# Products of ones in three waits of TensorE, ahead of and inside the first attention block

## The edit

Two helpers issue n products of a 128 x 128 tile of ones with itself, in float32, one into PSUM bank 3 and one into bank 7. They are called 56 times ahead of the first projection, 20 times ahead of its third pair of blocks, and 16 times ahead of the first transposes. The wait for the tile of ones moves to the front. One modulation piece moves from ahead of `scores(2)` to behind it. The old definition of `keep_on`, used by later layer norms, moves up unchanged.

```diff
+    def keep_on(n):
+
+        for _ in range(n):
+            mm(PS[:, 3, 0:P], m.ONES, m.ONES, True, True)
+
+    def keep_on_spare(n):
+
+        for _ in range(n):
+            mm(PS[:, 7, 0:P], m.ONES, m.ONES, True, True)
+
...
     for j in range(2):
         ada_piece(E_PIECES[j], PS[:, 6, j:j + 1])
+    pe.wait_ge(s.ones, 1)
+    keep_on(56)
     for p in range(3):
+        if p == 2:
+            keep_on_spare(20)
         for part in QKV_PARTS[p]:
             columns(p, part)
         if p == 0:
             ada_piece(E_PIECES[2], PS[:, 6, 2:3])
     pe.wait_ge(s.t2, KT)
-    pe.wait_ge(s.ones, 1)
     columns(3, "C")
...
     rotate(4)
-    for j in range(2):
-        ada_piece(E_PIECES[3 + j], PS[:, 2, j:j + 1])
+    ada_piece(E_PIECES[3], PS[:, 2, 0:1])
     scores(2)
+    ada_piece(E_PIECES[4], PS[:, 2, 1:2])
+    keep_on(16)
     attend(0)
     attend(1)
```

More of the change, by code:

```diff
@@ L631, in tensor_program @@
         ins.then_inc(s.used, 1)
-    def keep_on(n):
-        for _ in range(n):
-            mm(PS[:, 3, 0:P], m.ONES, m.ONES, True, True)
     def layer_norm(r, between=()):
```

## What the kernel has to compute

```python
def first_block(x, c, ada_w, ...):                 # x: 1 x 256 x 1024, c: 1 x 1024
    shift, scale, gate = ada_modulation(c, ada_w[0, 0], ada_b[0, 0])   # silu(c) @ w + b, in three parts
    h = x * (1.0 + scale) + shift
    y = windowed_gqa(h, attn_w_in[0], attn_w_out[0], attn_sinks[0])
    x = layer_norm(DN_ALPHA * x + (1.0 + gate) * y, ln_g[0, 0], ln_b[0, 0])
    ...

def windowed_gqa(h, w_in, w_out, sinks):           # 8 query heads, 2 key/value heads, head size 128
    q, k, v = split(h @ w_in)                      # 1024 x 1536
    q, k = partial_rope(q), partial_rope(k)
    probs = softmax(mask(q @ k.T) with sinks)
    return (probs @ v) @ w_out
```

## The kernel as it stood

| | |
|---|---|
| three runs | 1360.96, 1365.72, 1366.62 us; median 1365.72 us |
| span of the profiled execution | 1360.7 us |
| TensorE busy | 1288.1 us, 95% of the span |
| VectorE, ScalarE busy | 1023.7 us (75%), 708.4 us (52%) |
| chain that ended last | TensorE 72%, VectorE 17%, DMA 5%, ScalarE 3% |
| HBM read | 305.82 MB, mean 226 GB/s |

### One profiled run, no edit

How to read it: one execution, slowest core, us unless ns; L and a number is a source line. 1 busy time by engine, 2 the same in 40 slices (tenths; PEclk the granted TensorE clock), 3 DMA queues, 4 the chain that set the end, 5 groups by cost and what they waited for, 6 DMA issues and landing times.

```text
span 1360.7 us, 20143 instructions
## 1 busy us (share of the span) xinstructions
PE 1288.1 (95%) x7900; PEld 1150.5 (85%) x7900; DVE 1023.7 (75%) x1461; ACT 708.4 (52%) x978; POOL 0.4 (0%) x5
## 2 busy tenths in 40 slices
PE   6988999999999999999999899998899999999996
PEld 6867899999878888999998688988788878878775
DVE  5785777877668997788887848775768679688695
ACT  3452455553468854544454544332557557566564
POOL 0000000000000000000000000000000000000000
PEclk9989999999999999999999899999899999999999
DMA  8838786777386766758671622220458869788782
GB/s 340 327 122 304 295 319 237 292 263 263 117 331 222 260 210 264 272 190 300 241 263 42 241 99 79 92 74 1 174 174 309 307 227 349 250 295 300 243 285 86
DMA packets 82687, 308.18 MB, mean 226 GB/s; under 512 B 9313, under 2 KB 9569, under 8 KB 81825
## 3 DMA queue, kind: packets, MB, share of 16 engines
q1 hardware_dynamic: 80352, 292.59, 60.4%
q10 hardware_dynamic: 2240, 14.31, 2.7%
HBM read 305.82 MB, written 1.05 MB: 226 GB/s over the span
## 4 chain that ended last, share of the span: by engine, by line
PE 72%; DVE 17%; DMA 5%; ACT 3%; issue 2%; ACTq 0%; DVEq 0%; SPq 0%
PE ps L468 71%; DMA ring<-stream 5%; DVE junk L427 3%; DVE w_low L427 2%; DVE ti L427 1%; ACT w_high L427 1%; DVE hsc L427 1%; DVE rs L427 1%; DVE sc L427 1%; PE ps L1137 1%; DVE t_two L427 1%; DVE sm L427 1%; DVE y_experts L427 1%; DVE x_low L427 1%; DVE y L427 0%
## 5 line engine op out<-in xcount | busy, mean ns | idle before, releaser
L427 DVE TENSOR_TENSOR w_low<-ring,w_high 128x1024 fp32r<-128x1024 f32 x368 | 442.6, 1223 | 137.0 <-ACT w_high L427 134.4
L427 ACT ACTIVATE w_high<-ring 128x1024 fp32r<-128x1024 f32 x368 | 386.3, 1059 | 301.6 <-PE ps L468 178.7
L468 PE MATMUL ps<-x_high,w_high 128*128 128x256 f32 (+1 forms) x816 | 239.8, 294 | 17.8 <-DVE x_low L427 11.0
L468 PE MATMUL ps<-x_high,w_low 128*128 128x256 f32 (+1 forms) x816 | 236.2, 289 | 0.0
L468 PE MATMUL ps<-x_low,w_high 128*128 128x256 f32 (+1 forms) x816 | 235.8, 289 | 0.0
L427 DVE CUSTOM_DVE_ANT_0 junk<-ring,cond 128x1024 f32<-128x1024 f32 x139 | 167.8, 1224 | 34.8 <-DMA ring<-stream 23.7
L468 PEld LDWEIGHTS ps<-x_high,w_high 128*128 128x128 f32 x816 | 155.9, 191 | 25.8 <-DVE w_low L427 11.1
L468 PEld LDWEIGHTS ps<-x_low,w_high 128*128 128x128 f32 x816 | 156.4, 192 | 1.7
L468 PEld LDWEIGHTS ps<-x_high,w_low 128*128 128x128 f32 x816 | 155.4, 190 | 1.7
L468 PE MATMUL ps<-h_high,w_high 128*128 128x256 f32 x512 | 145.1, 283 | 6.4 <-DVE h_low L427 4.4
L468 PE MATMUL ps<-h_high,w_low 128*128 128x256 f32 x512 | 144.8, 283 | 0.0
(11 more groups left out here) (324 smaller groups left out, 1936.0 us busy)
## 6 DMA issues: line engine op xcount, KB each, us to landing
ring<-stream SPq DMA_DIRECT2D x364, 512.0 KB, 5.2
ring<-moe SPq DMA_DIRECT2D x192, 512.0 KB, 4.9
gw<-gw ACTq DMA_DIRECT2D x1, 3840.0 KB, 16.0
tab_two<-tab ACTq DMA_DIRECT2D x1, 2824.0 KB, 14.1
cond<-cvec ACTq DMA_DIRECT2D x2, 512.0 KB, 5.7
x<-xT ACTq DMA_DIRECT2D x1, 1024.0 KB, 11.7
ctx_first<-ctxT ACTq DMA_DIRECT2D x1, 1024.0 KB, 4.7
ctx<-ctxT ACTq DMA_DIRECT2D x1, 1024.0 KB, 4.8
```

Source lines behind the costliest of these rows:

```text
L427: return op(*a, **k).then_inc(self.sem, by)
L468: return pe.matmul(out, stationary, moving, start=start, stop=stop, skip_group_check=True)
```

## Forecast, written ahead of the run

The prediction put TensorE on the chain of waits, its delay passing into the ring load behind it. Terms of +4.4, +1.0 and nothing made +5.4 us on 1365.7 us: 1371 us, eight in ten between 1364 and 1377 us.

## Measured

The edit cost 0.86% of the run time.

| | before | after |
|---|---|---|
| median, four runs each | 1366.17 us | 1377.73 us |
| lowest to highest | 1360.96 to 1367.07 us | 1377.26 to 1378.58 us |
| ratio, 95% interval | | 1.0086 [1.0064, 1.0108] |
| span of the profiled execution | 1360.7 us | 1376.0 us |
| TensorE busy | 1288.1 us | 1311.8 us |

The kernel is slower by 0.86%, 8.7 to 14.8 us by the interval. The profiled execution of before is among its fastest, so the 15.3 us between the two spans overstate the change; the ratio is the measure.

The account below looks back on a forecast made before the run.

Parts of the forecast that it names:

- the last place: Ahead of the first transposes: 16 products and a moved piece push them perhaps 1.5 us, clock returns 0.7 us; counted as nothing.
- First wait: Ahead of the first projection: 56 products last 14.0 us against 8.2 us idle, less 1.4 us of clock, +4.4 us.
- the clock gain: Avoiding the low clock at the opening of the first projection and of the third pair wins 1.4 us each.
- Second wait: Ahead of the third pair: 20 products take 4.5 us against 2.05 us idle, less 1.4 us of clock, +1.0 us.
- the first two terms: Ahead of the first projection and the third pair: +4.4 us and +1.0 us, together +5.4 us.
- the third: Ahead of the first transposes: nothing counted, as VectorE has its own work while they are pushed by perhaps 1.5 us.
- The route through the ring: After the first projection: TensorE's delay passes through a slot freed late into the 3.80 us ring load issued at 32.41 us.
- the other side: If loads ran ahead of TensorE and gaps absorbed its late start, clock gains and the transposes' 0.7 us stay: 1362 us.

## Review

### Why the prediction was wrong

**The main cause.** The loss of 0.86%, about 11.7 us, comes for the larger part from the last of the three places, ahead of the first transposes. With the moved modulation piece and the 16 products there alone, the kernel was 8.1 us slower (4.1 to 12.0; 6.2 us by the medians). With the 56 and 20 products of the first two waits alone it was 3.1 us slower (0.8 to 5.6; 2.8 us by the medians). Together that is 11.2 us. The two intervals overlap a little; the trace of the change has the same order, 6.5 us in the last place and 5.3 us ahead of it.

**The step that failed: the last place was counted as nothing.** The prediction had the piece and the 16 products push the first transposes by perhaps 1.5 us, gave 0.7 us back for the faster clock, and let VectorE's other work hide the rest. In the trace the transposes are 8.5 us late (93.94 us against 80.15 us, less the 5.26 us by which all that comes before is late). The 1.5 us had no working behind it: at the prediction's own 0.22 to 0.25 us for a product, the price at the full clock, the 16 alone come to 3.5 to 4.0 us. Two things were missed. First, moving the piece freed no time. The scores that it had stood ahead of wait in their middle for VectorE's rotation of the last heads, and they end at the same moment in both traces once the shift is taken off (79.99 and 79.98 us). The piece had lain in a wait of its own, and now its 3.4 us lie on the path. Second, this stretch runs at the low clock. The granted clock is 0.50 from 79 to 92 us, behind modulation products with one moving column and ahead of 1.75 us of idle time inside the scores, and the 16 products took 5.8 us. VectorE hid little: of the 8.5 us, 0.74 us go off for the shorter transposes and 1.33 us for its slack, and 6.46 us are left, by which its third pass over the scores is late.

**Each half of that place costs by itself.** With the piece moved alone the kernel was 3.6 us slower (1.4 to 5.7; only 1.1 us by the medians), with the 16 products alone 2.3 us (0.4 to 4.1; 2.1 us by the medians). In the second, pieces in their old place, the products took 4.86 us, and the sum of the same terms (4.34 late, 0.74 and 1.33 off) gives the 2.3 us measured.

**First wait: right in kind, and near in size, in part by luck.** The prediction had 56 products last 14.0 us in a gap of 8.2 us, and 4.4 us of loss left after the clock gain. They took 15.4 us in the trace of the change and 14.2 us with the first two waits alone, and the first projection started 6.4 us late, not 5.8 us. The clock gave 1.35 us back in the first pair, as forecast. Another 0.67 us came back because a late TensorE no longer waits for weights inside the second pair (0.37 us of idle time before), which the prediction had not counted. So at the end of the second pair it was 4.4 us late (46.13 against 41.72 us).

**Second wait: right as a term of the sum.** 20 products were to take 4.5 us and cost 1.0 us net. They took 4.6 us, and the delay grew from 4.4 us to 6.7 us at the start of the third pair (50.51 against 43.77 us). The clock gain is there: the pair's products follow by 0.12 us, where it had been 0.21 us, and from there to the first pass over the scores it is 1.5 us less. At that pass the trace is 5.26 us late; 5.4 us had been forecast.

**But 5.4 us was read off one early trace.** In three other traces without the products of the first two waits that pass starts 0.5 to 1.2 us later than in the one the forecast used, as the weight piece ahead of the third pair's activations reached ScalarE at 40.6 to 41.2 us and not at 40.06 us. Against the mean of the four, the two traces with 56 and 20 products are 4.0 us late on the mean. So the first two terms were somewhat too large, the third far too small, and the sum came out at 1371 us, with a range that ended at 1377 us, under the 1377.7 us measured.

**The route through the ring was real, but the 20 products hid it.** The prediction sent the delay through a freed slot into a load. The next two weight pieces did reach ScalarE 4.6 and 5.4 us later, and the activations of the third pair were ready 5.4 us later (49.05 against 43.62 us). TensorE, still on products of ones, came later yet, at 50.51 us, so in the chain of waits its own work fills all of 4.91 to 72.90 us. Without the 20 products the third pair could have started near 49.2 us, only 1.3 us earlier, and would have lost the 1.5 us of clock. By this estimate the 56 products cost all of the delay, and the 20 behind them next to nothing, where the prediction had 4.4 and 1.0 us.

**The way to a faster kernel was not far off.** The prediction named 1362 us as the other side, if only the clock gains stayed. Its condition, loads ahead of TensorE, was not met. But with 27 and 8 products, cut to what the two idle stretches held, and the last place as before, the kernel took 1364.8 us, 2.7 us less (0.1 to 5.2), and the first pass over the scores started 1.9 us earlier than that mean of four. The interval nearly reaches zero. The filler does work when it ends with the wait; the numbers 56 and 20 made it a loss.

**The clock.** One product of the first projection followed the other by 0.21 us before, and by 0.12 us with 27 products of ones ahead of it. The Trainium skill, "TensorE: Matmul & The Clock Gate", section "What's actually happening", says that "the default state is throttled, and activity releases the throttle". The traces agree, at 0.21 and 0.12 us. The 56 products had the same gain, and their length cost more than it brought.

**Open.** The products of the first two waits were not run apart, so the split between them is an estimate. Behind the fourth pass over the scores there is another stretch of low clock in five of the seven traces. From that pass to the output projection it is 12.38 us before and 12.37 us with the 16 products alone; 13.80 to 14.02 us in the three traces with the piece moved (13.90 us after the change); and 15.01 and 15.19 us in the two with products in the first two waits and the pieces in place. The traces fall into three groups by what was changed, but there is one trace of each kernel, and nothing was run on it. So 1.4 to 2.8 us there can be part of what each change costs, or chance.

### What to carry to other kernels

Filler for the clock is work on the path as soon as it outlasts the wait: take its length at the low clock for the part that runs there, size it to the shortest wait that the traces show, and leave a place alone where the engine idles for only a few tenths of a microsecond. Before moving work out of a stretch, look at whether what follows it waits for something else in the middle; then the work may have been free where it stood. Work that hides a wait hides a later arrival too: once TensorE ran late, the loads behind it came late as well. And a delay of a few microseconds should be read against more than one trace of the kernel before, when its runs spread over ten.

### What the runs showed of the hardware

- The modulation pieces kept TensorE busy in the records for 7.0 us ahead of the first wait (16 products with one moving column, 32 records of 0.22 us), and the products of ones that followed began at the low rate. In the windows of the changed kernel the records per 2 us reach 21 only from 18 us on, though the products of ones start at 11.75 us:

```profile
14.00:16.00 2.00, 2.00 (x12) 2.00 (x11) 1.61 (x6) 0.76 (x2) 0.00 (x0) 1.00 1.03 420
16.00:18.00 2.00, 2.00 (x14) 2.00 (x14) 1.73 (x4) 1.53 (x3) 0.00 (x0) 1.00 1.02 408
18.00:20.00 2.00, 2.00 (x21) 2.00 (x20) 1.48 (x2) 0.49 (x1) 0.00 (x0) 1.00 1.04 416
```

  In windows of 1 us the rise comes between 17 and 18 us here and with 27 products, and between 15 and 16 us in the kernel with the first two waits alone, which issues the same products there.

- The same windows show a granted clock of 1.00 throughout, though the rate nearly doubles in them (12 to 21 records). At the start of these traces the clock column is no evidence; the distance from record to record is.
- In all seven traces the granted clock falls from 1.00 to 0.50 between 71 and 80 us, during the modulation products ahead of `scores(2)` or within 1 us behind them, though TensorE's records leave at most 0.35 us idle in the 4 us before. With these products in place it was low for about 7 us in three traces and for 10 us in one, and with one piece of them moved behind the scores for 14 to 17 us in three.
- The same 16 products of ones took 5.8, 6.3 and 4.9 us in three kernels, by when the clock rose within them, and 56 took 15.4 and 14.2 us. Here the filler had no fixed price.
- The kernel before spread from 1361.6 to 1372.3 us over 27 runs on one chip, as much as the effect that was looked for.
